# Order of the first loads: the first sixth of x alone, weights and later sixths chained in the order of their use

### What is the reference?

```python
def short_conv_mixer(h, w_in, w_conv, w_out):       # h = rmsnorm(x, g)
    bcx = jnp.einsum('bsd,de->bse', h, w_in)        # D = 2048 -> 3D
    gb, gc, xs = jnp.split(bcx, 3, axis=-1)
    y = gb * causal_dwconv3(gc * xs, w_conv)
    return jnp.einsum('bsd,de->bse', y, w_out)
```

### Which lines change?

Before, GpSimd's queue was handed sixth 0, weight blocks 0 and 1, sixth 1, weight blocks 2 and 3, with no wait; SyncE's queue was handed the constants and sixths 2 and 3, with no wait. After, all sixths go through SyncE's queue and all weight blocks through GpSimd's. Sixths 1 and 2 each wait for weight block w - 1 to have landed; weight blocks 0, 1, 2, 3 wait for loads of sixths 0, 0, 1, 2. The loads of sixths 2 and 3 also stand behind stores 0, 1 and 2. ScalarE does one extra Square on a single column before its first wait for x.

```diff
@@ way_in_x
         if w > 2:
             e.wait_ge(*k.at("hA", w - 3, 4 * g + 3))
+        elif w:
+            e.wait_ge(*k.at("wa", w - 1))
         e.do.dma_start(out=k.xw[w, g][:, :], ...)
@@ way_in_scalar
     e.wait_ge(*k.at("eps"))
+    e.do.activation(out=k.tmps[7][:, 0:1], in_=k.eps[:, :], func=AF.Square)
     squares(0, 0, 16)
@@ way_in_sync
+    way_in_x(k, e, 0)
     e.do.dma_start(out=k.cst[:, :], in_=k.cst_d).then_inc(*k.land("cst", "cst"))
-    way_in_x(k, e, 2)
-    way_in_x(k, e, 3)
+    way_in_x(k, e, 1)
     store(0)
     store(1)
+    way_in_x(k, e, 2)
+    store(2)
+    way_in_x(k, e, 3)
+    store(3)
     way_in_x(k, e, 4)
-    for u in range(2, 6):
+    for u in range(4, 6):
         store(u)
     way_in_x(k, e, 5)
@@ way_in_pool
-    way_in_x(k, e, 0)
+    e.wait_ge(*k.at("xw", 0, 1))
     way_in_weights(k, e, 0)
+    e.wait_ge(*k.at("xw", 0, 3))
     way_in_weights(k, e, 1)
-    way_in_x(k, e, 1)
+    e.wait_ge(*k.at("xw", 1, 1))
     way_in_weights(k, e, 2)
+    e.wait_ge(*k.at("xw", 2, 1))
     way_in_weights(k, e, 3)
```

### Where does the old version spend its time?

How to read it: one execution, slowest core, us unless ns; L and a number is a source line. 1 busy time by engine, 2 the same in 40 slices (tenths; PEclk the granted TensorE clock), 3 DMA queues, 4 the chain that set the end, 5 groups by cost and what they waited for, 6 DMA issues and landing times.

```text
span 5089.0 us, 91006 instructions; the slowest of 8 cores (5056.3 to 5089.0 us)
## 1 busy us (share of the span) xinstructions
PE 4862.7 (96%) x33616; PEld 3274.3 (64%) x33616; DVE 3429.7 (67%) x5101; ACT 1629.8 (32%) x3026; POOL 904.6 (18%) x680
## 2 busy tenths in 40 slices
PE   6999999899999999999989999989999999999887
PEld 3566656566666666666667677756666666666554
DVE  4556635777777777677864243577777777767776
ACT  2233321245445454100013233224454544410000
POOL 0000003222222222111110201022222222211111
PEclk9999999999999999999999999999999999999998
DMA  7146668665555544776763646456553233377876
GB/s 192 36 76 102 101 169 265 196 135 125 121 106 114 110 106 89 241 250 203 235 193 126 216 154 213 168 178 130 124 122 67 62 64 67 74 243 244 259 236 226
DMA packets 173094, 781.10 MB, mean 153 GB/s; under 512 B 17776, under 2 KB 20848, under 8 KB 131568
## 3 DMA queue, kind: packets, MB, share of 16 engines
q0 software_dynamic: 28416, 245.52, 25.1%
q1 hardware_dynamic: 104208, 267.55, 16.2%
q10 hardware_dynamic: 40032, 262.21, 15.5%
HBM read 836.51 MB, written 223.90 MB: 208 GB/s over the span
## 4 chain that ended last, share of the span: by engine, by line
PE 82%; DMA 9%; DVE 5%; issue 2%; ACT 1%; POOL 0%; DVEq 0%; SPq 0%; another core or an unknown queue 0%; POOLq 0%; ACTq 0%
PE ps L124 66%; PE ps L1367 15%; DMA xs<-xb 2%; DMA xl<-xs 2%; DMA xw<-xa 1%; DMA xs<-X 1%; DVE h L938 1%; DMA xb<-xs 1%; DMA xb<-xh 1%; DMA out<-xl 1%; DMA wA<-wu 1%; DMA X<-xs 1%; DVE FA L478 0%; DVE F L1474 0%; DMA F<-mq 0%
## 5 line engine op out<-in xcount | busy, mean ns | idle before, releaser
L124 PE MATMUL ps<-h,wA 128*128 128x344 bf16 x14784 | 2169.7, 310 | 40.9 <-DVE h L948 17.6
L124 PEld LDWEIGHTS ps<-h,wA 128*128 128x128 bf16 x14784 | 1444.9, 98 | 765.0 <-issue 56.5
L1169 DVE TENSOR_TENSOR ps<-ps,s 128x344 f32<-128x344 f32 x1056 | 521.8, 517 | 407.5 <-ACT s L1103 387.1
L1367 PE MATMUL ps<-F,wr 128*128 128x342 bf16 x3872 | 597.1, 309 | 12.7 <-DVE F L1474 12.7
L177 POOL TENSOR_TENSOR acc<-acc,sq 128x684 f32<-128x684 f32 (+5 forms) x168 | 299.0, 1780 | 1623.2 <-ACT sq L166 862.1
L1228 POOL TENSOR_TENSOR mo<-Tg,Ta 128x684 bf16<-128x684 f32 x264 | 443.0, 1686 | 689.3 <-DVE Ta L1176 676.4
L1176 DVE SCALAR_TENSOR_TENSOR Tg<-ps,cst,Tg 128x684 f32<-128x684 f32 x528 | 488.2, 925 | 28.5 <-DVE Tg L1176 1.4
L1176 DVE SCALAR_TENSOR_TENSOR Ta<-ps,cst,Ta 128x684 f32<-128x684 f32 x528 | 488.1, 925 | 27.8 <-DVE Ta L1176 0.5
L1367 PEld LDWEIGHTS ps<-F,wr 128*128 128x128 bf16 x3872 | 375.2, 97 | 204.4 <-issue 15.2
L1367 PE MATMUL ps<-F,wc 128*128 128x342 bf16 x2904 | 461.6, 312 | 38.8 <-DVE X L1510 25.5
L1103 ACT ACTIVATE s<-ps 128x344 f32<-128x344 f32 x1056 | 446.8, 450 | 89.8 <-PE ps L124 88.9
(11 more groups left out here) (114 smaller groups left out, 3998.9 us busy)
## 6 DMA issues: line engine op xcount, KB each, us to landing
wr<-wdn ACTq DMA_DIRECT2D x96, 1408.0 KB, 8.9
wA<-f_up POOLq DMA_DIRECT2D x80, 1024.0 KB, 8.6
wb<-wb ACTq DMA_DIRECT2D x72, 1024.0 KB, 5.6
mq<-mo SPq DMA_DIRECT2D x132, 342.0 KB, 6.3
wdn<-f_dn POOLq DMA_DIRECT2D x32, 1408.0 KB, 17.2
X<-xs SPq DMA_DIRECT2D x48, 684.0 KB, 10.7
F<-mq POOLq DMA_DIRECT2D x20, 1368.0 KB, 17.5
xl<-xs SPq DMA_DIRECT2D x72, 343.0 KB, 6.3
```

The costliest lines, as they stand in the source:

```text
L124: ins = e.do.matmul(out, l, r, start=(start and i == 0), stop=(i == len(pairs) - 1), skip_group_check=not start)
L1169: e.do.tensor_tensor(out=b, in0=b, in1=up_copy(k, nm, n)[:, :], op=ALU.add).then_inc(*k.mark("vector", "into", l, n, bank))
L1367: ins = e.do.matmul(k.bank(bank, 0, NN), wt[:, kk * 128:(kk + 1) * 128], k.F[buf][:, kk * MK + f * NN:kk * MK + (f + 1) * NN], start=(star ...
```

### How long did it take before?

| | before |
|---|---|
| time, median of 3 runs | 5098.47 us (5089.3 to 5448.29) |
| profiled execution, its own time | 5090.61 us |
| span of its slowest core (core 1) | 5089.0 us |
| spans of all cores | 5056.3 to 5089.0 us |
| TensorE busy | 4862.7 us, 96% of the span |
| VectorE busy | 3429.7 us, 67% |
| ScalarE busy | 1629.8 us, 32% |
| chain that ended last | TensorE 82%, DMA 9%, VectorE 5% |

### Did it help?

Change in run time: -0.41%.

The changed kernel took 5079.7 us at the median of 33 executions (the kernel before, in the same comparison, 5100.29 us), 0.9959 of the kernel before, with a 95% interval of 0.9943 to 0.9975: about 21 us won, with 13 to 29 us inside the interval.

A forecast was written before the change was run, and what follows sets the result against it. The kernel was taken as bound by TensorE (busy 96%), with loads binding the start; the second sixth's unit starting near 56 instead of 69.5 us wins 13.5 us, so 5,095 - 14 = 5,081 us, range 5,064 to 5,100 us.

The forecast's parts named there:

- the loads bind the first 80 us and TensorE's idle time is all there is to win: Start of the kernel: DMA engines 94% busy to 35 us, 100% to 80 us; most winnable is TensorE's idling before about 78 us.
- loads needed later take the rate: Start before the change: twenty loads share the rate, later weight blocks and sixths included, so the second sixth's unit starts at 69.52 us.
- The first unit near 25 us: Weight block 0, issued near 8 us, lands near 25 us; the first unit (9.51 us) ends near 35, not 44 us.
- The landings behind it: Loads at the start: sixth 0 lands near 14 us; weight block 0 is issued near 8 us and lands near 25 us.
- the early start comes from sixth 0 being alone: Start: sixth 0, 2.83 MB alone, takes 12 us and lands near 14 us; statistics and scaling run some 12 us earlier.
- The second sixth's unit near 56 us, 13.5 us won: After weight block 1's unit ends near 46 us, ScalarE finishes it; the second sixth's unit starts near 56 instead of 69.5 us.
- the gain is carried to the end: Behind the second sixth's unit TensorE hardly waits, sixth 2 landing near 62 us when needed, so 14 us come off the whole.
- The slower way: Casting queue underfed: weight blocks 0 and 1 take 30 us each, second sixth's unit starts near 84 us, whole takes 5,110 us.

### Why was the prediction right, and which term was too small?

Three starts are compared here, as means over the cores: of the first unit (weight block 0 with sixth 0), of the second sixth's unit (weight block 0 with sixth 1), and of the next stage, the products with the eighteen further weight blocks.

The main cause: before, sixths 2 and 3 of x stood in SyncE's queue from 1.5 us on and took three tenths of the DMA engines' time (29.1% from 5 to 50 us, 32.9% from 35 to 63 us, core 1) from GpSimd's queue, in which the first unit's operands and sixth 1 stood. Deferring them gives the early gain. With sixths 2 and 3 deferred alone the first unit started at 25.7 us instead of 34.6 us and the second sixth's unit at 50.8 us instead of 69.6 us; in the changed kernel they start at 25.4 and 51.1 us. With weight blocks 2 and 3 deferred alone the two starts stayed at 34.5 and 68.4 us (cores 4 to 7; 34.6 and 69.8 us on the same cores before). Deferring the weight blocks as well keeps the gain: the next stage, which began at 254.4 us before, began at 242.4 us with sixths 2 and 3 deferred and at 235.0 us with both.

- **That the loads bind the first 80 us and TensorE's idle time is all there is to win** was right. From 35 to 80 us the DMA share was 0.97 and the rate 233 GB/s (1.00 and 231 before), and TensorE's busy time in the first 80 us rose from 39.0 to 53.9 us.
- **That loads needed later take the rate** was right for sixths 2 and 3, and too broad for weight blocks 2 and 3. They were issued behind sixth 1 in the same queue and took little from it: their deferral alone moved the second sixth's unit by 1.4 us.
- **The first unit near 25 us** was met: 25.9 us on core 1, 25.4 us in the mean. The landings behind it were met less closely and made up for each other: sixth 0 landed at 15.1 us (forecast 14), weight block 0 was issued at 10.8 us (8) and landed at 25.7 us (25). That the early start comes from sixth 0 being alone did not bear out. Scaled, sixth 0 was ready by about 21.5 us, and the unit waited for weight block 0. With sixth 0 in its old queue and only the late loads deferred, its last part landed 2 us later (17.2 us) and the first unit still started at 25.7 us. Sixth 0 alone ahead, with the rest as before, gave 27.0 us, and the whole took 0.9997 [0.9969, 1.0026] of the time before.
- **The second sixth's unit near 56 us, 13.5 us won** is the term that was mis-sized. It started at 51.35 us on core 1, 18.2 us earlier than before. Half of the difference is the unit of weight block 1, forecast to end at 46 us and ended at 43.55 us; the other half is the step from there to the next unit, forecast as 10 us and measured as 7.8 us. Of the 10 us, 6.2 were read from the kernel before, and the rest, for ScalarE to finish the unit, was read from no row. ScalarE was done with that unit at 43.15 us and then waited 0.65 us for TensorE to free the buffers of the squares; the rest of the sums of squares ended at 47.4 us, and root, reciprocal and first scaled block took the time to 51.35 us.
- **That the gain is carried to the end** was right: 18.5 us at the second sixth's unit and 17.6 us at 237 us (means of the cores), 21 us [13, 29] in the whole. The forecast 14 us lies at the low end of that. That the forecast of 5,081 us is only 1 us from the measured 5079.7 us is luck: the gain was forecast some 7 us too small, and the base of 5,095 us, a figure between the two times known then (5090.61 and 5098.47 us), lies 5 us below the 5100.29 us that the kernel before took in the comparison.
- **The slower way**, in which the waits leave GpSimd's queue short of work and each of the first two weight blocks takes 30 us from issue to landing, did not come: weight block 0 took about 15 us and weight block 1 took 20.4 us. Its sum was wrong as well. It has weight block 1 issued when block 0 has landed (38 + 30 = 68 us), but the change issues it when sixth 0 has landed, near 14 us by the same forecast, so 30 us would have ended near 44 us. The DMA share up to 35 us stayed as it was (0.93 as against 0.94); the rate there fell from 233 to 198 GB/s. Weight blocks, which are cast on the way, move fewer bytes in the same time: in the kernel before, 1.56 MB in the 9 us from 26 to 35 us, when only they moved, or 173 GB/s at a full share; up to 35 us, 3.15 MB of them have moved in the changed kernel and 2.07 MB before.
- **The added waits are needed only for the new places in the queues.** With all of x in SyncE's queue and all weight blocks in GpSimd's and no waits, the first unit started at 50.9 us, 16 us later than before the change (about 8 us of that by the constants, which stood behind sixth 0), and the time was that of before (1.0005 [0.9972, 1.0038]). With the old places and only the late loads deferred, three waits and an order behind the stores gave the whole gain (235.0 us at the start of the next stage, against 236.8 us). The early Square gave nothing: without it the first unit starts at the same 25.4 us, as ScalarE makes up for the load of the activation table (1.28 us) before the last squares, which wait for the last load of sixth 0.

### What carries over to other kernels?

Where loads bind the start, ask for each load which other queue has work at that time, and hold back what is needed later in the other queue; what stands behind the needed load in its own queue takes little from it (1.4 us here, against 18.8 us for what stood in the other queue). Do not put the urgent plain loads in one queue and a run of casting loads in another without a wait between them: here that cost 16 us at the first unit. Ask which operand a unit waits for last before making the other one earlier. A small store that an engine waits for belongs ahead of large loads in its queue, not behind them.

### What did the runs show of the hardware that was not expected?

- With casting loads in GpSimd's queue and plain loads in SyncE's, the two shared the DMA engines by packets and not by time or bytes: 303 and 302 packets from 14 to 38 us, but 79.8% of the time for the casting queue and 21.4% for the plain one. In the kernel before the packets were 731 to 685 from 35 to 63 us. From 14 to 38 us the plain queue moved 1.44 MB, 60 GB/s.
- A store of 86 KB took 41.48 us to land behind eight loads of 688 KB in one queue, and the constants (424 KB) took 45.5 us behind sixth 0 with the casting queue full, on the slowest core of that run, against 4.0 us at the head of the queue before.
- The first table load took 1.28 us, and nothing on the path felt it. The Trainium skill, ScalarE: Activation LUTs, section "What ACT_TABLE_LOAD costs", gives about 1,283 ns for the load, which the trace agrees with.
